# Keys of both streams and the first values of x as three products of split halves, with the keys' weight slab loaded third

**Profiler page.** One profiled execution on the slowest core, in us unless ns is written; L12 is line 12 of the kernel. 1 busy time (PEld: TensorE's weight loads), 2 busy tenths in 40 slices (PEclk: granted clock), 3 DMA queues, 4 the chain that ended last, 5 costly groups with the idle time before them and its releaser, 6 DMA issues.

```text
span 1414.6 us, 23707 instructions
## 1 busy us (share of the span) xinstructions
PE 1226.6 (87%) x10375; PEld 981.5 (69%) x10375; DVE 609.0 (43%) x896; ACT 444.0 (31%) x587; POOL 0.2 (0%) x4
## 2 busy tenths in 40 slices
PE   5999998999887576676666799999999999999998
PEld 4588787997544243342333499879999898799997
DVE  2545333446321010110101366575555767655555
ACT  4642242524311010000000245453333446434332
POOL 0000000000000000000000000000000000000000
PEclk9999999999999888887888999999999999999999
DMA  9727657197999999999999972436354343455520
GB/s 342 296 95 236 218 179 253 60 340 289 411 414 427 429 428 429 426 427 429 429 429 427 402 263 76 174 120 237 139 219 177 138 150 150 158 191 188 206 92 30
DMA packets 88975, 372.04 MB, mean 263 GB/s; under 512 B 6474, under 2 KB 8312, under 8 KB 76348
## 3 DMA queue, kind: packets, MB, share of 16 engines
q1 hardware_dynamic: 88512, 370.00, 66.8%
q10 hardware_dynamic: 380, 0.81, 0.2%
HBM read 369.74 MB, written 1.05 MB: 262 GB/s over the span
## 4 chain that ended last, share of the span: by engine, by line
PE 66%; DMA 24%; ACT 4%; DVE 4%; issue 1%; SPq 1%; DVEq 0%; ACTq 0%
DMA arena<-in_moe_w 21%; PE ring L2303 7%; PE ring L1875 6%; PE ring L1877 6%; PE ring L1876 6%; PE acc L1978 4%; PE acc L1979 4%; PE acc L1980 4%; DMA arena<-in_w_mod 3%; PE ring L1858 2%; PE ring L2070 1%; PE acc L1875 1%; PE ring L2072 1%; PE ring L2071 1%; PE ring L1938 1%
## 5 line engine op out<-in xcount | busy, mean ns | idle before, releaser
L2303 PE MATMUL ring<-arena 128*32 128x256 f32 x2048 | 154.6, 468 | 82.2 <-DMA arena<-in_moe_w 75.7
L2303 PEld LDWEIGHTS ring<-arena 128*32 128x32 f32 x2048 | 80.2, 133 | 152.4 <-issue 69.5
L1206 DVE TENSOR_TENSOR wlo<-arena,whi 128x2048 fp32r<-128x2048 f32 x56 | 128.0, 2289 | 73.3 <-ACT whi L809 73.3
L809 ACT ACTIVATE whi<-arena 128x2048 fp32r<-128x2048 f32 x56 | 106.9, 1913 | 92.2 <-PE acc L1980 62.7
L1573 DVE TENSOR_TENSOR arena<-arena,ring 128x128 f32<-128x128 f32 x32 | 12.1, 379 | 267.4 <-ACT arena L1024 267.4
L1024 ACT ACTIVATE arena<-ring 128x128 f32<-128x128 f32 x32 | 8.9, 278 | 357.3 <-PE ring L2303 357.3
L1877 PE MATMUL ring<-xhi,wlo 128*128 128x256 f32 x320 | 90.6, 283 | 0.0
L1876 PE MATMUL ring<-xlo,whi 128*128 128x256 f32 x320 | 90.6, 283 | 0.0
L1875 PE MATMUL ring<-xhi,whi 128*128 128x256 f32 x320 | 90.5, 283 | 0.0
L2320 PE MATMUL ring<-arena 128*32 128x256 f32 x1024 | 61.9, 382 | 29.6 <-DVE arena L1576 27.5
L2320 PEld LDWEIGHTS ring<-arena 128*32 128x32 f32 x1024 | 31.5, 109 | 58.0 <-DVE arena L1576 31.7
(11 more groups left out here) (393 smaller groups left out, 2921.9 us busy)
## 6 DMA issues: line engine op xcount, KB each, us to landing
arena<-in_moe_w SPq DMA_DIRECT2D x95, 2048.0 KB, 22.1
arena<-in_mlp_w_in SPq DMA_DIRECT2D x16, 2048.0 KB, 9.0
arena<-in_mlp_w_out SPq DMA_DIRECT2D x16, 2048.0 KB, 7.7
arena<-in_w_mod SPq DMA_DIRECT2D x11, 2048.0 KB, 11.9
arena<-in_w_in SPq DMA_DIRECT2D x11, 2048.0 KB, 8.3
arena<-in_moba_w_qkv SPq DMA_DIRECT2D x6, 2048.0 KB, 18.7
arena<-in_dil_w_qkv SPq DMA_DIRECT2D x4, 2048.0 KB, 8.0
arena<-in_w_gla_br SPq DMA_DIRECT2D x2, 2048.0 KB, 9.4
```

The lines of the kernel that those rows point to most:

```text
L809: act.activation(hi, raw, ACT.Copy).then_inc(G["whi_ready"], 1)
L1206: dve.tensor_tensor(lo, raw, hi.bitcast(F32), ALU.subtract).then_inc(G["split_ready"], 1)
L2303: ins = pe.matmul(o, xs[:, kt, j, :], w[kt][g], start=(kt == 0), stop=(kt == KT - 1))
```

**Starting point.**

| what | before |
|---|---|
| median of three runs | 1419.88 us |
| the profiled execution, its span | 1416.43 us, 1414.6 us |
| TensorE busy | 1226.6 us (87%) |
| chain that ended last | PE 66%, DMA 24%, ACT 4%, DVE 4% |
| keys of x, `kT` (line 1858) | 42.93 to 58.67 us |
| first values of x, `v` 0 and 1 (line 1870) | 60.45 to 67.58 and 68.28 to 75.31 us |
| sums of the gates (lines 2047 to 2058) | 75.14 to 84.03 us |
| keys of the context, `kc` (lines 2070 to 2072) | 83.47 to 95.54 us |
| `mod` 5 (line 1938) | from 95.47 us |

**Computes.**

```python
sh1, sc1, g1, sh2, sc2, g2 = [m[:, None, :] for m in _adaln(c, w_mod[i], b_mod[i])]
csh1, csc1, cg1, csh2, csc2, cg2 = _adaln(c_ctx, w_mod[i], b_mod[i])
hc = _rmsnorm(ctx, norm1_g[i]) * (1 + csc1) + csh1
uc, qc, kc, vc, lfc, lbc, gc, gtc = _project(hc, *proj_params)
st_f = _gla_final_state(kc, vc, lfc)
st_b = _gla_final_state(_flip(kc), _flip(vc), _flip(lbc))
hx = _rmsnorm(x, norm1_g[i]) * (1 + sc1) + sh1
ux, qx, kx, vx, lfx, lbx, gx, gtx = _project(hx, *proj_params)
...
def _project(h, w_in, a2_f, ab_f, a2_b, ab_b):
    p = jnp.einsum('bld,de->ble', h, w_in)
    u, q, k, v, g, gates, lr = jnp.split(p, IN_SPLITS, axis=-1)
    lr_f, lr_b = jnp.split(lr, 2, axis=-1)
    la_f = log_sigmoid(matmul(lr_f, a2_f) + ab_f) / GLA_GATE_NORMALIZER
    ...
```

**Change tried.** The slab of the keys, `w_in` 2, is loaded third, between `mod` 2 and `mod` 1, into its own slot; `mod` 3 takes the slot of `mod` 0 and waits until that was read. The loads of the low-rank gates' weights move from the slab queue to ScalarE's queue, ahead of its first work. A slab is now split in two halves of 512 features by 512 columns. Both streams are split in halves of the features as each half is modulated. The keys of x are three fp32r products summed in two banks of `acc`: the first half of the features is done ahead of `mod` 1 and `mod` 3, the second between the gates. The keys of the context, in the other two banks of `acc`, move ahead of `mod` 4, and `v` 0 and 1 become three products. All products with tokens on the partitions are 512 columns wide where they were 256. The two fillers (`kept_busy`) around `mod` 3 become one ahead of the keys' first half.

```diff
-    order = [("mod", s) for s in MODS]
-    order += [("w_in", 2), ("w_in", 3), ("mod", 4), ("mod", 5), ("w_in", 1), ("mod", 6), ("w_in", 4), ("mod", 7), ("w_in", 0)]
+    order = [("mod", 0), ("mod", 2), ("w_in", 2), ("mod", 1), ("mod", 3), ("w_in", 3), ("mod", 4), ("mod", 5), ("w_in", 1), ("mod", 6), ("w_in", 4), ("mod", 7), ("w_in", 0)]
...
-    order += [("mod_rows", 4, "A"), ("v", 0, "A"), ("mod_bc", 4, "V"), ("v", 1, "A")]
+    order += [("mod_rows", 4, "A"), ("v", 0, "A"), ("v", 1, "A"), ("mod_bc", 4, "V")]
...
-            c = slice(256 * u, 256 * u + 256)
-            return view(n, KT, 512)[:, :, c], prehi[i % 2], prelo[SLOT_OF[n]][:, :, c]
+            k = slice(KT // 2 * u, KT // 2 * (u + 1))
+            return view(n, KT, 512)[:, k, :], prehi[i % 2], prelo[SLOT_OF[n]][:, k, :]
...
 # ScalarE
+            act.dma_start(w_lr[:, :, :], a["w_in"][0][:, 5632:5664].rearrange("(k p) n -> p k n", p=P)).then_inc(lr_in, 16)
+            for j in range(4):
+                d = "fb"[j % 2]
+                act.dma_start(a2[32 * j:32 * j + RANK, :], a["gla_a2_" + d][0]).then_inc(lr_in, 16)
+                act.dma_start(a2[32 * j + RANK:32 * j + RANK + 1, :], a["gla_ab_" + d]).then_inc(lr_in, 16)
...
             mod_rows(0)
             mod_rows(2)
+            pre_hi(0)
+            x_hi(0)
+            c_affine(0)
+            c_hi(0)
+            pre_hi(1)
             mod_rows(1)
-            c_affine(0)
             mod_rows(3)
             c_affine(1)
+            x_hi(1)
+            c_hi(1)
...
 # VectorE, for each half q of the features
                 for kt in range(4 * q, 4 * q + 4):
-                    dve.tensor_scalar(hT[:, kt, :], xT[:, kt, :], scale1[:, 0, kt:kt + 1], mod[:, kt, 0:1], ALU.mult, ALU.add).then_inc(G["h_ready"], 1)
+                    dve.tensor_scalar(x_mod[:, kt, :], xT[:, kt, :], scale1[:, 0, kt:kt + 1], mod[:, kt, 0:1], ALU.mult, ALU.add).then_inc(G["h_ready"], 1)
+                dve.wait_ge(G["h_ready"], 4 * q + 4)
+                if q == 0:
+                    pre_lo(0)
+                x_lo(q)
+                c_lo(q)
+                if q == 0:
+                    pre_lo(1)
...
 # TensorE
-                    kept_busy(acc[:, 1, 512:], 8, P)
...
-                        kept_busy(acc[:, 1, 512:], 4, P)
...
+            def keys_x(u, passes, i):
+
+                _, wh, wl = pre_half(u)
+                for p_ in passes:
+                    w, x = ((wh, hhi), (wl, hhi), (wh, hlo))[p_]
+                    for k in range(KT // 2):
+                        kt = KT // 2 * u + k
+                        for j in range(2):
+                            m = slice((2 * i + j) * P, (2 * i + j + 1) * P)
+                            ins = pe.matmul(kT_bank(i)[:, j * T:(j + 1) * T], w[:, k, m], x[:, kt, :], start=(kt == 0 and j == 0 and p_ == 0),
+                                            stop=(kt == KT - 1 and p_ == 2), skip_group_check=True)
+                return ins
+
+            def t_pre(o, i, hi, lo, tt):
+
+                u = PRE[i][2]
+                _, wh, wl = pre_half(i)
+                t_ = slice(tt * P, (tt + 1) * P)
+                for k in range(KT // 2):
+                    kt = KT // 2 * u + k
+                    pe.matmul(o, hi[:, kt, t_], wh[:, k, :], start=(kt == 0), stop=False, skip_group_check=True)
+                    pe.matmul(o, hi[:, kt, t_], wl[:, k, :], start=False, stop=False, skip_group_check=True)
+                    ins = pe.matmul(o, lo[:, kt, t_], wh[:, k, :], start=False, stop=(kt == KT - 1), skip_group_check=True)
+                return ins
+
-            for n, s in enumerate(MODS):
+            for s in MODS[:2]:
                 mod_rows(s)
-                if n:
-                    mod_cols(MODS[n - 1])
-            mod_cols(MODS[-1])
+            for s in MODS[:2]:
+                mod_cols(s)
+            kept_busy(acc[:, 1, 512:], 8, P)
+            pe.wait_ge(G["prehi_ready"], 1)
+            for p_, (what, n) in enumerate(((G["hhi_ready"], 1), (G["prelo_ready"], 1), (G["hlo_ready"], 1))):
+                pe.wait_ge(what, n)
+                for i in range(2):
+                    keys_x(0, (p_,), i)
+            for s in MODS[2:]:
+                mod_rows(s)
+            for s in MODS[2:]:
+                mod_cols(s)
+            pe.wait_ge(G["clo_ready"], 1)
+            t_pre(kc_bank(0), 0, chi, clo, 0)
             pe.wait_ge(lr_in, 16 * 9)
 ... lr as before
-            wk = arrive("w_in", 2, KT, 512)
-            for i in range(2):
-                full(fmajor(bank("kT", i), wk, hT, 2 * i * P, 2))
+            t_pre(kc_bank(1), 0, chi, clo, 1).then_inc(G["pre_used"], 1)
+            gates_of(0)
+            pe.wait_ge(G["prelo_ready"], 2)
+            pe.wait_ge(G["hlo_ready"], 2)
+            keys_x(1, (0, 1, 2), 0).then_inc(G["kT_done"], 1)
+            gates_of(1)
+            keys_x(1, (0, 1, 2), 1).then_inc(G["kT_done"], 1)
+            pe.wait_ge(G["clo_ready"], 2)
+            for tt in range(TT):
+                t_pre(kc_bank(tt), 1, chi, clo, tt).then_inc(G["kc_done"], 1)
...
             mod_rows(4)
-            values_x_or_c(0)
+            pre_tokens(2, [bank("v", i) for i in (0, 1)], hhi, hlo, last=False)
             pe.wait_ge(consts_in, 16)
             mod_bc(4)
-            values_x_or_c(1)
...
-            pe.wait_ge(G["clo_ready"], 1)
-            pre_tokens(0, [bank("kc", i) for i in range(2)], chi, clo)
             mod_rows(5)
             pre_tokens(2, [bank("v", i) for i in (2, 3)], chi, clo)
```

More of the change, by code:

```diff
@@ L117 @@
 MODS = (0, 2, 1, 3)
-MIXER_SLOT = {("mod", 0): 0, ("mod", 2): 1, ("mod", 1): 2, ("mod", 3): 3, ("w_in", 2): 0, ("w_in", 3): 1, ("w_in", 1): 0,
+MIXER_SLOT = {("mod", 0): 2, ("mod", 2): 1, ("mod", 1): 6, ("mod", 3): 2, ("w_in", 2): 0, ("w_in", 3): 1, ("w_in", 1): 0,
               ("w_in", 4): 1, ("w_in", 0): 0, ("w_in", 5): 1, ("w_in", 6): 2, ("w_in", 7): 3, ("w_in", 8): 0, ("w_in", 9): 1,
@@ L144, in bank_plan @@
     order += [("c_tiles", i, "A") for i in range(4)] + [("x_tiles", i, "V") for i in range(4)]
-    for n, s in enumerate(MODS):
-        order += [("mod_rows", s, "A")] + [("mod_cols", MODS[n - 1], "V")] * (n > 0)
-    order += [("mod_cols", MODS[-1], "V")]
+    for pair in (MODS[:2], MODS[2:]):
+        order += [("mod_rows", s, "A") for s in pair] + [("mod_cols", s, "V") for s in pair]
     order += [("lr", 0, "V")]
-    order += [("z", i, "V") for i in range(4)]
-    order += [("kT", i, "V") for i in range(2)]
-    order += [("mod_rows", 4, "A"), ("v", 0, "A"), ("mod_bc", 4, "V"), ("v", 1, "A")]
+    order += [("z", (tt, j), "V") for tt in range(TT) for j in range(4)]
+    order += [("mod_rows", 4, "A"), ("v", 0, "A"), ("v", 1, "A"), ("mod_bc", 4, "V")]
     order += [("cum", i, "A") for i in range(4)]
     order += [("remc", i, "A") for i in range(4)]
-    order += [("kc", i, "V") for i in range(2)]
     order += [("mod_rows", 5, "A"), ("v", 2, "A"), ("v", 3, "A"), ("mod_bc", 5, "V"), ("qT", 0, "V"), ("qT", 1, "V")]
@@ L287, in build @@
         sq = at(20 * K1, KT, T)
-        squares = [at(o * K1, D) for o in (20, 21, 24, 25)]
+        squares = [at(o * K1, D) for o in (20, 21, 38, 39)]
+        x_mod = at(32 * K1, KT, T)
+        c_mod = at(34 * K1, KT, T)
         cT = at(22 * K1, KT, T)
@@ L311, in build @@
         mod_row = at(44 * K1, 2, 512)
-        ez = [at(o * K1, 4, DK) for o in (20, 34)]
+        ez = [at(o * K1, 4, DK) for o in (40, 34)]
         bc_g1, bc_sh2, bc_n2 = (at(o * K1, D) for o in (16, 17, 26))
@@ L376, in build @@
         clo = split_at("clo", 22 * K1, KT, T)
-        prehi = [split_at(f"prehi{b}", (12 + 2 * b) * K1, KT, 256) for b in range(2)]
+        prehi = [split_at(f"prehi{b}", (12 + 2 * b) * K1, KT // 2, 512) for b in range(2)]
         prelo = [split_at(f"prelo{s}", SLAB * s, KT, 512) for s in range(2)]
@@ L390, in build @@
         w_rt = at(45 * K1 + 768, KT, NG + NE)
-        a2 = at(42 * K1, DK)
+        a2 = at(36 * K1 + 256, DK)
         rb = sb("rb", [NG + NE, 1])
@@ L538, in pre_half, with kT_bank, kc_bank @@
             n = SLAB_AT["w_in", s]
-            c = slice(256 * u, 256 * u + 256)
-            return view(n, KT, 512)[:, :, c], prehi[i % 2], prelo[SLOT_OF[n]][:, :, c]
+            k = slice(KT // 2 * u, KT // 2 * (u + 1))
+            return view(n, KT, 512)[:, k, :], prehi[i % 2], prelo[SLOT_OF[n]][:, k, :]
         def pre_finished(i):
             _, s, u = PRE[i]
+            if u and s == 2:
+                return G["kc_done"], TT
             if u:
-                return bank_full, BANK_AT[{2: ("kc", 1), 3: ("v", 3), 1: ("qT", 1), 4: ("v", 7)}[s]] + 1
-            return (bank_full, BANK_AT["qT", 0] + 1) if s == 1 else (G["pre_used"], (2, 3, 4).index(s) + 1)
+                return bank_full, BANK_AT[{3: ("v", 3), 1: ("qT", 1), 4: ("v", 7)}[s]] + 1
+            return G["pre_used"], (2, 3, 1, 4).index(s) + 1
+        def kT_bank(i):
+            return acc[:, 0, 512 * i:512 * i + 512]
+        def kc_bank(tt):
```

(146 more changed lines are left out.)

4 lines of the change are left out of this document (1 added, 3 removed).

**Predicted.** TensorE's chain of waits bounds the first 150 us, and the gain there lasts to the end: 4.2 + 2.9 + 2.5 + 5.8 + 2.0 - 6.5 = 10.9 us, so 1409 us, range 1404 to 1414.

**After the run.** Change in run time: -0.43%.

The change took 1415.03 us (median of 17 runs, 1409.23 to 1419.11) where the kernel before took 1421.05 us (17 runs, 1416.14 to 1422.81): a ratio of 0.9957, 95% interval 0.9943 to 0.9971. So the change is faster, by 6.0 us in the medians of the first job and by 10.6 us in those of the second (6 and 8 us by the ratios). The forecast was 11 us; 1415.03 lies 1 us outside its range, and 1410.17 inside it.

The account below looks back on a forecast made before the run.

Parts of the forecast that it names:

- the sum for the stage up to `mod` 3: Ahead of the gates: later slabs cost 6.5 us, dropped fillers return about 2.0, the keys' first half fills the wait.
- 6.5 us for the later slabs: Loads of the third and fourth modulation slabs: 5.5 us delay from the keys' slab, perhaps 1 us from small gate loads.
- 2.0 us back for fillers: TensorE around `mod` 3: about 2 us of fillers go and count as gain.
- the keys' first half as hidden in the wait: Half of the keys' products, 5.8 us, move into the time in which the last modulation slabs arrive.
- the term of 5.5 us for the keys' slab: Keys' slab ahead of the third modulation slab delays it and the fourth by 2.1 MB at 384 GB/s, 5.5 us.
- the small loads cost 1.7 us where the forecast had 1: Small gate loads moved into the full stretch of transfers: perhaps 1 us more.
- this way to a slower end: Keys' first half waits for splitting, `mod` 3 for its slot, TensorE's clock falls: about 1425 us; chance of slower 0.03.
- The term of the first values: First values of x, twice about 7.0 us in float32, become 48 x 0.23 = 11.0 us: 2.9 us less.
- The term of the keys: Float32 keys of x, 15.74 us, become 96 x 0.12 = 11.5 us: 4.2 us less.
- without a gap from the gates on: TensorE, once the modulation slabs are in, works without a gap from the gates to the queries.
- 0.5 for the wider keys of the context: 512-column products save 0.5 us in each of five further blocks, about 2.5 us in all.

Follow-up runs that it names:

- the first job: The change timed against the kernel before, 17 runs each: 1415.03 against 1421.05 us, ratio 0.9957.
- the first trace of the change: The change, traced against the one trace of the kernel before: traced execution 1418.31 against 1416.43 us.
- the second trace of the change: The change unaltered, traced again beside the kernel with the small loads back in the slab queue: traced run 1407.89 us.
- the second job: The change unaltered, timed again with the kernel before and the kernel with the small loads back: 1410.17 against 1420.77 us, ratio 0.9942.

**Why the prediction was wrong in size, and right in direction.**

**The main cause of the gain is TensorE's shorter chain in the first 95 us.** The float32 keys of x stood on the chain with 15.74 us; in the change only their second half does, two pieces of about 3.06 us. The first half went into the time ahead of the last two modulation slabs. The slab with which all stages meet again, `mod` 5, began at 95.47 us before, and at 90.70 and 89.62 us in two traces of the change: 4.8 and 5.9 us earlier. The wider products and the rest brought the lead to 5.9 and 8.2 us at 230 us. The medians, 6.0 and 10.6 us lower in two jobs with ratios of 0.9957 (0.9943 to 0.9971) and 0.9942 (0.9917 to 0.9966), are of that size. That what TensorE gains there reaches the end is borne out by these medians, not by every trace: the first lost its lead on the way. The share of the keys is read from the chains; no run put the keys alone back to float32.

**The third place of the keys' slab is a small gain.** With it loaded fifth, and its splits and first products moved behind it, `mod` 3 was done 6.5 us earlier, but TensorE then waited for that slab's split, and `mod` 4 began 2.6 us later than in the first trace of the change, some 1.7 us of it from a low clock; the kernel took 0.9982 of the time before (0.9964 to 1.0).

**The step that failed first is the sum for the stage up to `mod` 3, the last of the four modulation slabs that both streams need: the fillers in it were worth far less than booked, and that slab came later.** The forecast charged 6.5 us for the later slabs, gave 2.0 us back for fillers that go (products whose results nobody uses), and took the keys' first half as hidden in the wait: `mod` 3 done 4.5 us later than before. Measured it was 7.1 us later in the second trace of the change and 8.2 in the first.

The fillers ran while TensorE waited for data. Before, the last part of the slab of `mod` 3 landed at 32.05 us (issued at 16.25 us, 15.8 us to landing), and TensorE took it at 32.50, behind the last filler. So without them it could have begun only some 0.4 us earlier, not 2.0. Besides, only 1.2 us of them went: twelve fillers took 3.2 us before, and eight still take 2.0 in the change. With 17 fillers in the place of these eight, 2.0 us more of TensorE's time, `mod` 3 was done at 40.51 us where the second trace of the change had 40.60.

The slab itself landed at 39.50 us in that second trace, 7.4 us later than before, where the forecast had 6.5. With only the small loads of the gates' weights moved back behind `mod` 3 it landed at 37.82 us, 5.8 us later. So the term of 5.5 us for the keys' slab was nearly right, and the small loads cost 1.7 us where the forecast had 1. The two terms, 1.6 us for the fillers and 0.9 for the slab, are 2.5 of the 2.6 us that the second trace missed.

The keys' first half, on the other hand, was hidden while the clock stayed up. TensorE did stand for 2.62 us ahead of it, for ScalarE's rounding of the slab (1.91 us) and of x (0.96 us), which the forecast had taken to be in time. But in the second trace the half ended at 36.3 us, `mod` 1 followed, and TensorE then still waited 0.46 us for the slab of `mod` 3. Four traces of kernels with one edit each (more fillers, the first values in float32, the small loads back in two) show that wait too, of 0.25 to 0.78 us. Only in the first trace, with a granted clock of 0.66 from 30 to 35 us, did the half end as late as 38.1 us and hold up `mod` 3 by another 1.05 us. The forecast had named this way to a slower end, waits for the split with a low clock behind them; it cost 1 us in one trace, not the time of the whole gain.

**The term of the first values was mis-sized too.** It had 2.9 us. With these two products put back to float32 alone, the stage from `mod` 4 to `mod` 5 took 25.4 us where the change took 23.9, so it is worth 1.4. The 1.06 us that TensorE waits for the slab's last `lo` part ate most of the difference. That part is late because ScalarE's two exponentials and two logarithms over the gates, about 10 us with their table loads, come ahead of its half of the slab, and VectorE's four subtractions behind them.

**The term of the keys was somewhat too large, and another that was left out made up for it.** The 15.74 us of before were partly at the low clock (0.90 granted from 43 to 60 us); a block of the same 64 float32 pieces took 13.82 us later in the same trace. The forecast took TensorE to work without a gap from the gates on, but two waits of 1.35 and 0.63 us stood around the gates; they vanished in the change. So from the end of `mod` 3 to `mod` 5 the change took 49.0 us in both traces where before took 62.0: 12.9 us less, and the terms for this stretch, 4.2 + 5.8 + 2.9 and 0.5 for the wider keys of the context, had 13.4. That these are so close is partly luck, as two errors cancel in it.

**The spread of single runs goes with TensorE's clock, and where the clock falls changes from run to run.** The traced execution of the change lost 2.6 us behind TensorE's wait for a weight split at about 230 us and 1.6 us behind the last split of the mixer, at about 327 us, and ended behind the traced one of before. There its granted clock was 0.75 and 0.57 (230 to 235 and 235 to 240 us), and 0.81 and 0.85 (325 to 330 and 330 to 335 us), the first of these falls behind pauses of TensorE of 1.26 and 1.97 us. A kernel with only the small loads moved back had the same two pauses in two executions, and kept its clock there in one and lost it in the other, with products every 0.12 us and then every 0.21 us; the change itself lost it in its keys' first half in one trace and not in the other. The Trainium skill, in "TensorE: Matmul & The Clock Gate", part 1, says that the gate's observation is free-running and does not start anew with a kernel, so that the same kernel varies from run to run. The pair of traces agrees that one kernel varies; no run here shows the observation itself. Falls of this kind also stand in the trace of before (0.66 from 220 to 225 us). The change's median clock was 0.956 in the first job and 0.959 in the second; as its 17 runs of the first spread over 9.9 us between 0.952 and 0.960, an estimate from these puts 4 us on that. That the second job's median, 1410.17 us, comes close to the forecast of 1409 is then in good part luck.

What remains open: between the first experts, at about 360 us, and the last of their products, at 795.2 us before, the lead over the one trace of before shrank by 0.8 to 1.8 us in all seven traces of the new kernels, in a stage where the transfers run at 428 GB/s. Behind it the lead changed by -1.5 to +3.3 us from trace to trace. No run looked for the cause of either.

**What to carry to other kernels.**

What is taken out of a wait is no gain in itself: ask what ends the wait. Fillers that run while a slab is on its way can be dropped without a gain, and what the loads ahead of that slab do to its landing is the price to work out. Work moved ahead into the wait is hidden if it, and the work that stands behind it, end before the data lands, and a low clock can undo that; its start is the moment at which its own operands are ready, their split on another engine included. When a float32 product is replaced by three rounded ones, the price includes the `hi` and `lo` parts of the slab at that point of the other engines' queues; look up what stands ahead of them. Before a stage's time is taken as a saving, compare it with the same shape at the full clock elsewhere in the trace, and read gains of half a per cent at a common point of the stages, over several traces, and not from two totals.

**What the runs showed of the hardware.**

Nine small loads on ScalarE's queue at the start of the kernel go with a fall of all transfers from 387 to 341 GB/s from 10 to 20 us, 0.46 MB less moved in that time (46 GB/s x 10 us), although 0.22 MB of the loads themselves count in it; with them behind `mod` 3 the rate was 387 and 388. The Trainium skill, in "DMA: Bandwidth & Descriptors", under "Why small descriptors are slow (HBM only)", names a fixed cost for each packet. The largest of these loads has rows of 128 bytes (32 columns of float32), and the fall agrees with that, though no run here separates the size of the rows from the number of the loads or their queue. At the end no difference can be seen: 1412.07 us with them moved back against 1410.17 us of the change in the same job, with overlapping intervals of the ratio to before (0.9901 to 0.9958 and 0.9917 to 0.9966).

The times of one and the same kernel spread over some 10 us, 0.7%, from run to run, and in the 17 runs of the change they mostly follow the mean granted clock: 0.960 at 1409.23 us and 0.952 at 1419.11 us, with 0.954 at 1411.52 us as an exception.
